# S5 preparation from power rows and table angles, and one plain row block fewer in layer 0's second feed-forward product

### Which function is being tuned?

```python
# S5, per direction (forward, backward), 64 groups of 16 channels, 64 complex states per group
dt = exp(log_step);  mag = exp(lr * dt)
ab_re, ab_im = mag * cos(li * dt), mag * sin(li * dt)
f = (ab - 1) / (lr + i li)                      # f_re, f_im
bb_re = f_re * b_re - f_im * b_im
bb_im = f_re * b_im + f_im * b_re
h_t = ab * h_(t-1) + bb @ u_t                   # scan over 256 tokens
y_t = Re(c @ h_t), summed over both directions, + d_skip * u
...
# layer 0, feed-forward
x = x + gate_f * (square(relu(h @ w_fc1)) @ w_fc2)     # 1024 -> 4096 -> 1024
```

### What was edited?

The powers of the decay are computed once for all 8 tiles on VectorE (exponents 1 to 4), transposed in one TensorE job of four 128x128 transposes (axt), written to DRAM and read back per tile as rows replicated over 16 partitions. The host gives B already in the transposed layout, replicated (s5_b), so GpSimd makes the input weights of a tile with four large operations, in the layout in which they are used. The rotation tables are no longer made by doubling: GpSimd forms the angles, reduced to a fraction of a turn, and ScalarE takes their sines. The output weights of a tile take six GpSimd operations, from factors that VectorE prepares (f times the powers). The 16 wt jobs, their ScalarE copies and their DMAs go away; the lag products (kl) move to other places in the list. In layer 0's second feed-forward product, block 1 of 8 becomes a split block, and block 0 alone stays plain.

```diff
-WT_AFTER = {4: 2, 9: 3, 13: 4}
-KL_AFTER = {2: 1, 7: 2, 11: 3, 15: 4}
-SIDE_WT = {1: 5, 3: 6, 5: 7}
-SIDE_KL = {2: 5, 4: 6}
+KL_AFTER = {1: 3, 4: 4, 8: 5, 11: 6, 15: 7}
...
-        FC2 = 2
+        FC2 = 1
...
# SP queue, first transfers
-            sp.dma_start(prep[:, 0:192], a["s5_scal"]).then_inc(s("s5_in"), 16)
+            sp.dma_start(prep[:, 0:256], a["s5_scal"]).then_inc(s("s5_in"), 16)
+            sp.dma_start(ident[:, :], a["ident"]).then_inc(s("s5_in"), 16)
...
# GpSimd: tables (the doubling loop of 26 steps for each k goes)
+            for k in range(8):
+                angle, spare = (tab_made[k][:, o:o + 512] for o in (0, 512))
+                pool.tensor_tensor(angle..., turn4[:, 8 * k:8 * k + 8]..., steps64..., ALU.mult).then_inc(s("angle"), 1)
+                pool.tensor_scalar(spare, angle, ROUND, None, ALU.add).then_inc(s("angle"), 1)
+                pool.tensor_scalar(spare, spare, ROUND, None, ALU.subtract).then_inc(s("angle"), 1)
+                pool.tensor_tensor(angle, angle, spare, ALU.subtract).then_inc(s("angle"), 1)
+            job_wait(pool, "av0")
+            for k in range(8):
+                if k in (0, 3):
+                    pool.wait_ge(s("s5a"), TABLES_DONE[1 if k else 0])
+                pool.dma_start(tab_d[k], tab_made[k]).then_inc(s("tab_out" + TAB_HOME[k]), 16)
...
# GpSimd: input and output weights of tile k (32 steps before)
+                pool.wait_ge(s("rows_in"), 32 * (k + 1))
+                step(pool.tensor_tensor(x_part, x_b[:, :, ::-1, :], x_pow[:, :, 1:2, :].broadcast_to([P, 8, 2, 64]), ALU.mult))
+                step(pool.tensor_tensor(x_b, x_b, x_pow[:, :, 0:1, :].broadcast_to([P, 8, 2, 64]), ALU.mult))
+                step(pool.tensor_tensor(x_b[:, :, 0, :], x_b[:, :, 0, :], x_part[:, :, 0, :], ALU.subtract))
+                step(pool.tensor_tensor(x_b[:, :, 1, :], x_b[:, :, 1, :], x_part[:, :, 1, :], ALU.add))
                 if k:
                     job_wait(pool, f"kl{k - 1}")
                     pool.wait_ge(s("wout_out"), 16 * k)
+                pool.dma_start(win_d[k], tabw[:, 1024:2048]).then_inc(s("win_out"), 16)
                 if k < 7:
+                    load_rows()
                     pool.dma_start(bc[(k + 1) % 2], a["s5_bc"][k + 1]).then_inc(s(f"bc_in{(k + 1) % 2}"), 16)
+                step(pool.tensor_tensor(out_re, c_re, by_re, ALU.mult))
+                step(pool.tensor_tensor(out_im, c_re, by_im, ALU.mult))
+                step(pool.tensor_tensor(c_part, c_im, by_im, ALU.mult))
+                step(pool.tensor_tensor(out_re, out_re, c_part, ALU.add))
+                step(pool.tensor_tensor(c_part, c_im, by_re, ALU.mult))
+                if k < 7:
+                    pool.wait_ge(s("win_out"), 16 * (k + 1))
+                    pool.dma_start(tabw[:, 1024:2048], a["s5_b"][k + 1]).then_inc(s("rows_in"), 16)
+                step(pool.tensor_tensor(out_im, out_im, c_part, ALU.subtract))
...
# ScalarE
+            def table_sines(k):
+                act.wait_ge(s("angle"), 4 * k + 4)
+                cosine, sine = (tab_made[k][:, o:o + 512] for o in (0, 512))
+                act.activation(sine, cosine, ACT.Sin, scale=2 * PI_SAFE).then_inc(s("s5a"), 1)
+                act.activation(cosine, cosine, ACT.Sin, scale=PI_SAFE).then_inc(s("s5a"), 1)
+            def table_cosines(ks):          # Square, then 1 - 2 * square, of each k
...
+                if n == 0:                  # after the squares of the first norm
+                    for k in range(2):
+                        table_sines(k)
+                    job_wait(act, "axt")
+                    act.activation(rowed, ps("axt")..., ACT.Copy).then_inc(s("s5a"), 1)
+                    act.dma_start(pw_d.rearrange("m p s -> p m s"), rs...).then_inc(s("rows_out"), 16)
+                    table_sines(2)
                 if with_root:
                     root(f"ms{n}")
+                if n == 0:
+                    table_cosines((0, 1, 2))
...
             shift(0)
             ada_load(act, 5)
+            for k in range(3, 8):
+                table_sines(k)
+            table_cosines(range(3, 8))
...
-            def s5_weights_out(k):          # two copies and two DMAs for each k
...
# VectorE
             ada_acc(0)
+            s5_powers()                     # 24 small operations
             for k in range(1, 4):
...
             norm(0, False)
-            s5_scalars()                    # 23 small operations
+            s5_scalars()                    # 40 small operations
             ada_acc(4)
...
# TensorE
             ada(0)
             mean_squares(0)
-            for k in range(1, EARLY_ADA):
+            ada(1)
+            begin("axt")
+            pe.wait_ge(s("s5_in"), 32)
+            pe.wait_ge(s("pool_const"), 11)
+            pe.wait_ge(s("power_rows"), 12)
+            for j in range(4):
+                last = pe.transpose(ps("axt")[:, P * j:P * j + P], by_row[:, P * j:P * j + P], ident[:, :])
+            end(last)
+            for k in range(2, EARLY_ADA):
                 ada(k)
...
-            def s5_weights(k):              # wt{k}.0 and wt{k}.1
-                pe.wait_ge(s("tab_step"), x_steps(k))
-                for d in range(2):
-                    begin(f"wt{k}.{d}")
-                    for q in range(4):
-                        for r in range(2):
-                            o = 128 * q + 64 * r
-                            for g in range(2):
-                                half = slice(64 * g, 64 * g + 64)
-                                last = mm(ps(f"wt{k}.{d}")[half, o:o + 64], x_pow[half, 4 * d + q, r, :], ident[half, half], start=True, stop=True)
-                    end(last)
...
-            rows_split(sums, FC, FC2, 8, ..., lambda: s5_lags(7))
-            pe.wait_ge(s("wtc"), 16)
+            rows_split(sums, FC, FC2, 8, ...)
```

More of the change, by code:

```diff
@@ L89, in job_order @@
             jobs.append(f"ada{SIDE_ADA[b]}")
[L90 to L94, removed]
+    jobs += ["f2.0.0", "f2.0.1", "f2.0.2", "f2.0.3", "ada21", "ms2", "mms"]
     jobs += [f"uu{q}" for q in range(4)] + [f"v{n}" for n in range(3)] + [f"dd{q}" for q in range(4)] + ["v3"]
@@ L137 @@
 BANKS = 6
-LATE_WEIGHTS = ("wt5.0", "wt5.1", "kl5", "wt6.0", "wt6.1", "kl6", "wt7.0", "wt7.1", "kl7")
 DRIVES = 5
 S5_JOBS = tuple([f"v{n}" for n in range(16)] + [f"dd{q}" for q in range(4)] + [f"z{k}" for k in range(8)])
-ROTATING = [name for name in JOBS if not name.startswith("ada") and name not in LATE_WEIGHTS + S5_JOBS]
+ROTATING = [name for name in JOBS if not name.startswith("ada") and name not in S5_JOBS]
 TURN = {name: i for i, name in enumerate(ROTATING)}
@@ L231, in build @@
         mag4 = early[:, 0:64]
[L232 to L235, removed]
         sc = [prep[:, 64 * i:64 * i + 64] for i in range(23)]
-        tm = tabw[:, 2048:3072].rearrange("p (f n c t) -> p f n c t", f=2, n=8, c=2)
+        turn4, steps64, dt_, c1, s1 = sc[19], sc[3], sc[21], sc[17], sc[16]
+        pw_re, pw_im = (prep[:, o:o + 256].rearrange("p (e n) -> p e n", e=4) for o in (1472, 1728))
+        pair_a, pair_b = (prep[:, o:o + 256].rearrange("p (e n) -> p e n", e=4) for o in (704, 960))
+        by_row = early[:, 64:576]
+        power_rows = by_row.rearrange("p (j k d q r) -> p j k d q r", j=4, k=8, d=2, q=4)
+        g_re, ng_im = (early[:, o:o + 320].rearrange("p (n j) -> p n j", j=5) for o in (832, 1152))
+        rowed = rs[:, :].rearrange("p (g j s) -> p j g s", j=4, g=2)
+        tab_at = ([(tabw, 1024 * i) for i in range(3)] + [(tmp, 0), (tmp, 1024), (yt, 0), (yt, 1024), (prep, 2176)])
+        TAB_HOME = ("_set",) * 3 + ("_late",) * 4 + ("_set",)
+        tab_made = [v[:, o:o + 1024] for v, o in tab_at]
         sel = s5c[:, 0:512].rearrange("p (j m) -> p j m", j=4)
@@ L240, in build @@
         diag16 = s5c[:, 640:656]
[L243 to L249, removed]
+        x_pow, x_b, x_part = (tabw[:, 1024 * i:1024 * i + 1024].rearrange("p (n r s) -> p n r s", n=8, r=2) for i in range(3))
+        c_part = tabw[:, 2048:2688].rearrange("p (n j c) -> p n j c", n=8, j=5)
+        bc = [prep[:, 0:768], early[:, 64:832]]
+        b_diag = [v[:, 0:512].rearrange("p (n r c) -> p n r c", n=8, r=2) for v in bc]
+        c_in = [v[:, 512:768].rearrange("p (n r c) -> p n r c", n=8, r=2) for v in bc]
         c_pow = prep[:, 1024:2304].rearrange("p (n r m) -> p n r m", n=8, r=2)
@@ L733, in powers @@
[L733 to L741, removed]
-                                            one_way(view, steps, e - 1, d)[:, :, ::-1, :],
-                                            imag[:, 8 * k + 4 * d:8 * k + 4 * d + 4].unsqueeze(3).broadcast_to([P, 4, 2, 16]), ALU.mult))
@@ L745, in total @@
[L745 to L751 removed]
+            for j, d in ((3, 0), (0, 1)):
+                for r in range(2):
+                    pool.memset(power_rows[:, j, :, d, :, r], 1.0 - r).then_inc(s("pool_const"), 1)
@@ L752, in _, with settled @@
+            def settled():
+                pool.wait_ge(s("pool_step"), done[0])
```

(116 more changed lines are left out.)

217 lines of the change are left out of this document (68 added, 149 removed), and 4 rows, old and new, of the table jobs.

### Where does the old version spend its time?

The page is one execution under the profiler, slowest core; times in us unless marked ns, Lnnn a source line. Parts: engine busy times, 40 slices in busy tenths (PEclk is TensorE's granted clock), DMA queues, the critical chain, the costliest instruction groups (busy, mean ns, idle before and its releaser), DMA issues.

```text
span 1222.1 us, 24460 instructions
## 1 busy us (share of the span) xinstructions
PE 1181.8 (97%) x10684; PEld 1113.0 (91%) x10684; DVE 856.5 (70%) x953; ACT 531.9 (44%) x675; POOL 434.5 (36%) x575
## 2 busy tenths in 40 slices
PE   6899999999999987999999999999999999999998
PEld 5786788999899977999999999898889999999998
DVE  5699898877679489847896343758885566666633
ACT  2130243543234254436454333466488535444331
POOL 7999689999989526400000001000000031000000
PEclk9899999999999999999999999999999999999999
DMA  9982777988887565374655455444333454545541
GB/s 346 395 329 104 243 257 263 360 301 324 324 313 269 213 234 194 119 256 152 233 181 188 159 205 181 160 143 145 132 136 129 151 182 164 195 154 203 190 159 66
DMA packets 112122, 258.18 MB, mean 211 GB/s; under 512 B 5120, under 2 KB 8848, under 8 KB 111888
## 3 DMA queue, kind: packets, MB, share of 16 engines
q1 hardware_dynamic: 83056, 196.18, 45.1%
q10 hardware_dynamic: 25504, 46.81, 10.8%
q0 software_dynamic: 3456, 13.63, 2.9%
HBM read 241.93 MB, written 14.68 MB: 210 GB/s over the span
## 4 chain that ended last, share of the span: by engine, by line
PE 69%; POOL 15%; issue 2%; DVE 1%; ACT 0%; DMA 0%; DVEq 0%; POOLq 0%
PE bank L1987 69%; POOL tabw L741 6%; POOL tabw L738 3%; POOL prep L746 3%; POOL tabw L746 1%; POOL tabw L777 1%; POOL tabw L779 0%; DMA prep<-in_s_bc 0%; POOL tabw L758 0%; PE bank L2560 0%; POOL s_wout L794 0%; DVE h_in L1408 0%; POOL memory_kv L774 0%; ACT prep L1076 0%; ACT ada_slot_split L919 0%
## 5 line engine op out<-in xcount | busy, mean ns | idle before, releaser
L1987 PE MATMUL bank<-squares_split,ring_split 128*128 128x256 f32 x1056 | 299.4, 284 | 0.0
L1987 PEld LDWEIGHTS bank<-squares_split,ring_split 128*128 128x128 f32 x1056 | 203.4, 193 | 0.0
L1380 DVE SCALAR_TENSOR_TENSOR ada_acc<-ada_slot,cact,ada_acc 128x512 f32<-128x512 f32 x150 | 134.8, 899 | 5.1
L1987 PE MATMUL bank<-ada_slot_split,ring_split 128*128 128x256 f32 x432 | 122.3, 283 | 0.0
L1432 DVE TENSOR_TENSOR ring_split<-ring,ada_slot_split 128x2048 fp32r<-128x2048 f32 (+1 forms) x31 | 70.1, 2264 | 55.8 <-ACT ada_slot_split L919 55.8
L1987 PE MATMUL bank<-big_split,ring_split 128*128 128x256 f32 x352 | 99.5, 283 | 0.0
L831 POOL TENSOR_TENSOR y_cat<-y_cat,tmp 128x512 f32<-128x512 f32 x8 | 10.7, 1339 | 235.8 <-DVE tmp L1891 235.8
L817 POOL TENSOR_TENSOR squares<-squares 128x512 f32<-128x512 f32 x4 | 5.5, 1384 | 240.7 <-ACT squares L1137 194.5
L1987 PE MATMUL bank<-big_split,ada_slot_split 128*128 128x256 f32 x296 | 84.9, 287 | 0.0
L1987 PEld LDWEIGHTS bank<-ada_slot_split,ring_split 128*128 128x128 f32 x432 | 82.9, 192 | 0.0
L1432 DVE TENSOR_TENSOR ring_split<-ring,tabw_split 128x2048 fp32r<-128x2048 f32 x22 | 50.4, 2291 | 41.3 <-ACT tabw_split L919 41.3
(11 more groups left out here) (440 smaller groups left out, 3865.6 us busy)
## 6 DMA issues: line engine op xcount, KB each, us to landing
ring<-in_w_fc SPq DMA_DIRECT2D x32, 2048.0 KB, 8.8
ada_slot<-in_ada_w ACTq DMA_DIRECT2D x20, 2048.0 KB, 11.3
ring<-in_w_in SPq DMA_DIRECT2D x18, 2048.0 KB, 8.3
ring<-in_w_ffn_gate SPq DMA_DIRECT2D x5, 2048.0 KB, 7.9
ring<-in_w_ffn_up SPq DMA_DIRECT2D x5, 2048.0 KB, 7.8
ring<-in_w_ffn_down SPq DMA_DIRECT2D x5, 2048.0 KB, 7.9
ring<-in_w_out SPq DMA_DIRECT2D x4, 2048.0 KB, 8.2
ring<-in_w_branch SPq DMA_DIRECT2D x3, 2048.0 KB, 8.0
```

Of the source, the lines that this page charges most:

```text
L1380: stt(acc, w[:, slab, :], cact[:, slab:slab + 1], acc, ALU.mult, ALU.add)\
L1987: return pe.matmul(*args, skip_group_check=True, **kw)
```

### How fast was the old version?

| what | value |
|---|---|
| median of 3 runs | 1223.61 us (1219.14 to 1223.66) |
| profiled execution: span (no separate time of it is listed) | 1222.1 us |
| TensorE matmul busy | 1181.8 us, 97% |
| VectorE busy | 856.5 us, 70% |
| ScalarE busy | 531.9 us, 44% |
| GpSimd busy | 434.5 us, 36%, nearly all in the first 410 us |
| transfers | 258.18 MB, mean 211 GB/s |
| mean granted TensorE clock | 0.989 of full |

### What was expected?

TensorE was taken to bound the kernel where the change acts: 22.3 us removed, less charges for the start, the second product and earlier lag products, net about 17 us, giving 1206 us, 8 times in 10 between 1197 and 1216 us.

### What happened to the run time?

The kernel now needs 3.2% more time.

The changed kernel takes 1260.44 us (median of 4 runs, 1259.84 to 1263.41) against 1223.63 us for the kernel before (4 runs): ratio 1.0317, 95% interval 1.0285 to 1.0349. It is 36.8 us slower, where 17 us of gain were forecast.

A forecast was written before the change was run, and what follows sets the result against it.

The forecast's parts named there:

- TensorE bounds the kernel where the change acts: Over 240-430 us TensorE is almost always busy, so work taken off its queue shortens the time almost in full.
- the sum: The forecast's account for the whole kernel: 22.3 us removed, less the added costs, net about 17 us gained.
- gets far fewer, larger operations: At the lag products, TensorE's 2.1 us wait on GpSimd should go, because GpSimd's operations become fewer and larger.
- The removed work: Sixteen transposing jobs 16.7 us, GpSimd wait 2.1 us, plain row block made split 3.5 us: 22.3 us in all.
- the 2 us that it left for the powers: Between first and second modulation sums: 5.8 us of VectorE operations, 3.88 us idle there, about 2 us left over.
- The scalars between the first norm and the fifth modulation sum: The longer scalar part should fit into 7.90 us of idle time before the fifth sum.
- the idle gaps that were to take it up: Later idle gaps at the start should mostly take up the about 2 us left by the powers.
- crowded transfers at 1232 us: Table writes, row reloads and earlier splitting crowd transfers; panels come late, about 1232 us; slower by over 0.5% had 0.05.
- 3.5 us of gain: Second feed-forward product: one plain row block at 14.9 us becomes a split block at 11.4 us.
- 3 us of charge: Second product: VectorE needs 13 us per block against 12.4 us on TensorE; 3 us charged for that.

### Why was the prediction wrong?

The forecast was 1206 us, and the kernel took 1260.4. **The main cause is that GpSimd's arithmetic for the S5 weights, now in fewer and longer operations, holds up VectorE.** The change makes the S5 weights of a tile in ten GpSimd operations of 512 to 1024 elements, which take 1.3 to 2.9 us in the mean. VectorE's modulation sums, which read two large inputs from SBUF, went from 953 to 1374 ns beside them, and take 751 ns when that arithmetic is left out. VectorE was then busy 174.07 of the 184 us from the output product to the end of the first feed-forward product, TensorE waited behind it for 34.5 us there, and that stretch grew by 38.4 us, more than the whole loss of 36.8 us.

That the arithmetic is the cause is shown by leaving it out: the kernel took 1234.6 us with every transfer kept, and 1211.4 us with the loads for that arithmetic left out as well; with the loads alone left out it took 1266.9 us. That the length of the operations matters is shown for VectorE's sums, not for the kernel's time: cut into shorter operations the same arithmetic held the sums less, but the kernel took 1274.3 us, with TensorE waiting 51.4 us for GpSimd, which needed longer for it.

- **"TensorE bounds the kernel where the change acts" is the step that failed.** It was read from the kernel before, where TensorE was busy 97.93 of 100 us over 240 to 340 us, and the sum took the times of VectorE's instructions as fixed. But VectorE was already busy 71.71 us of those, and how long its instructions last depends on what GpSimd does. After the change VectorE was busy 97.56 us and TensorE 82.68. No rival was given on this ground.
- **That GpSimd "gets far fewer, larger operations" was counted as a gain only** (2.1 us of waiting saved; 0.4 us of it stayed). From the output product to the end of the first feed-forward product GpSimd was busy for about as long as before (139.60 us against 142.81), and VectorE still got slower. The modulation sums that ran beside GpSimd's arithmetic there took 962 ns before and 2062 ns after; with the ten operations cut into 24 they took 1328 ns, with GpSimd busier. That VectorE instructions with one large input in PSUM did not change (472 and 471 ns), though some ran beside GpSimd's arithmetic, points to the reading of SBUF as the place where the two engines meet. The Trainium skill, page "SBUF — State Buffer", section "Who interferes with whom", states that a VectorE instruction with two SBUF inputs contends with a GpSimd instruction that reads SBUF, that one with at most one SBUF input outside its two-port modes does not, and, of the two-port modes, that whoever issues first has the shared ports for its whole instruction while the other is blocked. The trace agrees on who is held: one low part of the norm (`h_in_split`, two SBUF inputs) that takes 479 ns beside a quiet GpSimd lasted 4.16 us; but that hold ran over three GpSimd instructions of 1.3 us, not one.
- **The removed work is there, at most in about the size that was forecast.** The sixteen transposing jobs are gone from TensorE; the stretch of the second feed-forward product is 15.0 us shorter. With the weights' arithmetic and their loads both left out the kernel took 1211.4 us, and that still carries 7.4 us that the start lost (VectorE began the scaling of the mixer norm at 168.4 us, and at 161.0 before): about 1204 us without them, an estimate, 18 us under the kernel before, against the 22.3 us that the sum had as removed. It is an upper bound of the change's gain, since GpSimd is then almost idle there and VectorE's sums are shorter than even in the kernel before (751 against 953 ns).
- **The start was sized too low.** The sum charged 1 us for the four transposes and, to come out at 17 us, only 0.3 of the 2 us that it left for the powers; by the end of the first norm 10.2 us were lost. The powers, priced at 5.8 us in an idle gap of 3.88, took 7.9 us (16.09 to 23.96). The hold that the sum lacked acts here too: the twenty modulation sums ahead of the norm took 1099 ns each and not 767, 6.6 us in all, beside GpSimd's angle operations of 512 elements (1.1 to 1.8 us) in place of operations of 0.3 to 0.8 us; no run took the angle operations away. The scalars between the first norm and the fifth modulation sum grew from 7.9 to 14.4 us and did fit into the 7.90 us of idle time, as forecast, but that left only 1.3 us of it to make up for the late norm. With the powers moved behind the first norm, that norm came 8 us sooner and the gated product 0.4 us: the start is bound by VectorE's total, so the idle gaps that were to take it up were already the whole reserve.
- **The rival that was given, crowded transfers at 1232 us, was not what happened.** With 7 MB of loads taken away and the arithmetic kept, the kernel took 1266.9 us, no faster. The limit exists behind the first: with the arithmetic alone left out it took 1234.6 us, with ScalarE waiting up to 11.0 us for one weight panel at a DMA share of 0.96, and with the loads left out too 23.2 us less. So a mend of GpSimd's part alone would not have reached the forecast.
- **In the second product 3.5 us of gain and 3 us of charge were set against each other, and neither shows in the time.** The charge was for VectorE; but GpSimd is idle by then and TensorE has no gap at all (102.00 of 102 us busy). With the plain block put back alone that stretch grew by 2.4 us, but the kernel took 1259.72 us, which can't be told from 1260.44.

Left open: whether short GpSimd operations would win if the lag products stood later in TensorE's list, since cut into 24 GpSimd's work grew to 171.39 us and TensorE waited 51.4 us for it; how much of the loss is TensorE's lower clock (0.86 of full over that stretch, after its waits), which no run separated from the waits; and the 3.6 us by which the S5 stretch of layer 1 grew.

### What carries over to other kernels?

Price work on GpSimd twice: for its own time, and for every instruction of VectorE with two SBUF inputs that runs beside it, by rows of the same instruction where it meets GpSimd's arithmetic and where it does not (here 2062 against 750 ns). Merging small GpSimd operations into long ones can slow the kernel although GpSimd is busy no longer than before, so ask first whether VectorE has that much slack in the stretch: at 71.71 of 100 us busy it had not. Look too for GpSimd operations that follow one another without a wait: here one VectorE instruction was held over the whole run of them. When an experiment removes a cause and gets back less than the loss, remove the next suspect together with it: here transfers cost nothing alone and 23.2 us once the arithmetic was out of the way.

### What did the runs show of the hardware that was not expected?

- How long one modulation sum of 512 elements takes when it meets GpSimd's arithmetic: 962 ns beside instructions of mostly 0.8 to 1.3 us at a busy share of 0.95, 1328 ns beside the cut instructions of 0.8 to 1.4 us at 0.84, 2062 ns beside those of 1.3 to 2.9 us at 0.76, and 2501 ns beside the same instructions when they did not wait for loads (share 0.70). Those that met none took 750 to 761 ns in the same four runs, and 751 ns with GpSimd almost idle. Neither GpSimd's busy share nor the length of one instruction orders these times alone.
- One long hold may span several GpSimd instructions: 4.16 us over three of 1.3 us, and 4.8 and 4.9 us over six cut ones of 0.7 to 0.8 us, which follow each other without a wait. How often a sum fell on such a run differed: five times without load waits (2501 ns in the mean), twice with them (2062 ns).
- Taking 7 MB of transfers away made the kernel no faster (1266.9 against 1260.4 us): GpSimd, which does the harm, no longer waited for its loads (0.1 us in place of 19.4), and the sums took longer.
- An operation with one large SBUF input and a scalar for each partition was held as well: the first sum of each group went from 481 ns (GpSimd quiet) to 1292 ns. The same section of the Trainium skill's page "SBUF — State Buffer" says that such an operation can take the shared ports too, in its two-port modes; the trace agrees in the time.
